# Joins on VectorE alone with three units in the ramp, table loads placed ahead, and the up projection scaled in place in PSUM

### Which function is being tuned?

```python
h = rmsnorm(x, norm_mix_pre)
x = x + rmsnorm(hybrid_mixer(h, ...), norm_mix_post)      # ends in @ w_out
h = rmsnorm(x, norm_xa_pre)
q = h @ w_q;  k, v = split(rmsnorm(mem) @ w_kv)           # float32 throughout
x = x + rmsnorm(softmax(q k^T / 16) v @ w_o, norm_xa_post)
h = rmsnorm(x, norm_ffn_pre)
z = causal_dwconv(h @ w_up)                               # 1024 -> 2 * 2816, 3 taps
g, up = split(z)
x = x + rmsnorm((gelu(g) * up) @ w_down, norm_ffn_post)
```

### Which lines change?

- `Join`: GpSimd no longer takes blocks 2, 4 and 7; VectorE does all eight, with the low halves between them and one more weight cast after block 3. The inverse root and the restoring of x come later, and the pairs of squares are added only once all low halves are there.
- The ramp carries a third unit from block 4 on, two of its blocks a step.
- At an eviction the cast of the next weight unit comes ahead of it; in the attention the factor is turned and the first softmax started before query 4; dummy activations (`table`) place ScalarE's loads of function tables; two casts of the down projection come ahead of the last gate; weights of the up projection are cast one unit sooner.
- The up projection's values are scaled in place in PSUM; `z` is gone, and a bank is free only after its taps.

```diff
-    def on_vector(self, dve):   # stretch/add on blocks of its own, GpSimd on (2, 4, 7)
+    def join(self, dve, k):
+        self.nc.vector.tensor_tensor(self.x[:, k], self.x[:, k], self.root_of, ALU.mult).then_inc(self.stretched, 1)
+        dve.wait_ge(self.stretched, k + 1)
+        self.nc.vector.tensor_tensor(self.y[:, k], self.x[:, k], self.y[:, k], ALU.add).then_inc(self.joined, 1)
...
+    def on_vector(self, dve, W, upto):
         dve.wait_ge(self.rooted, 1)
         dve.wait_ge(self.copied, KD)
+        for k in range(KD + 1):
+            if k < KD:
+                self.join(dve, k)
+            if k >= 1:
+                self.rest(dve, k - 1)
+            if k == 3:
+                W.lo(dve, upto)
+
+    def invert(self, dve):
         self.nc.vector.reciprocal(self.inverse, self.root_of).then_inc(self.inverted, 1)
...
     def on_pool(self, pool):
+        pool.wait_ge(self.h_lo, KD)
         for k in range(0, KD, 2):
             pool.wait_ge(self.again, k + 2)
             self.nc.gpsimd.tensor_tensor(self.sq[:, k], self.sq[:, k], self.sq[:, k + 1], ALU.add).then_inc(self.paired, 1)
+        pool.wait_ge(self.rooted, 1)
+        self.nc.gpsimd.tensor_tensor(self.square_of, self.root_of, self.root_of, ALU.mult).then_inc(self.root_squared, 1)
+
+    def restore(self, pool):
         pool.wait_ge(self.inverted, 1)
-        pool.wait_ge(self.joined[0], len(self.mine[0]))
+        pool.wait_ge(self.joined, KD)
         for k in range(KD):
             self.nc.gpsimd.tensor_tensor(self.x[:, k], self.y[:, k], self.inverse, ALU.mult).then_inc(self.restored, 1)
...
+                def table(function):
+                    nc.scalar.activation(first[:, :], C["eps"][:, :], function)
...
                 J1.root(act)
+                W.hi(act, QUERY + 3)
                 J1.cast(act)
...
                 J1.factor_root(act)
+                table(ACT.Exp)
                 query(3)
+                exponent(0)
                 query(4)
-                exponent(0)
...
                 exponent(3)
+                table(ACT.Sqrt)
                 W.hi(act, BACK + 3)
...
                 J2.root(act)
+                W.hi(act, UP + 3)
                 J2.cast(act)
...
                 J2.factor_root(act)
+                table(ACT.Gelu_apprx_tanh)
                 for i in range(FT):
                     for half in range(2):
                         u = 2 * i + half
-                        W.hi(act, UP + u + 3)
+                        W.hi(act, UP + u + 4)
...
-                        nc.scalar.activation(c[:, i % 2, half], z[:, i % 2, half, HALO:], ACT.Identity,
+                        nc.scalar.activation(c[:, i % 2, half], up_bank(u)[:, HALO:], ACT.Identity,
...
                 gelu(FT - 1)
+                table(ACT.Sqrt)
                 cast(FT - 1)
...
                 for n in range(KD):
+                    W.lo(dve, OUT + n + 3)
                     J1.evict(dve, PS[:, n % 2, 0:T], n)
-                    W.lo(dve, OUT + n + 3)
...
                 J1.floor(dve, PS[:, 6])
+                J1.factor_invert(dve)
                 query(3)
-                J1.factor_invert(dve)
-                query(4)
                 scale()
                 peaks(0)
                 normalize(0)
+                query(4)
+                p_rest(0)
                 query(5)
-                p_rest(0)
+                J1.invert(dve)
...
-                    W.lo(dve, min(BACK + n + 3, UP + 2))
-                J2.on_vector(dve)
+                J2.on_vector(dve, W, UP + 3)
...
                 def even(u):
-                    nc.vector.tensor_tensor(z[:, i % 2, half], up_bank(u), J2.factor, ALU.mult).then_inc(zed, 1)
+                    nc.vector.tensor_tensor(up_bank(u), up_bank(u), J2.factor, ALU.mult).then_inc(zed, 1)
...
-                        nc.vector.scalar_tensor_tensor(out=c[:, i % 2, half], in0=z[:, i % 2, half, j:j + OWN],
+                        nc.vector.scalar_tensor_tensor(out=c[:, i % 2, half], in0=up_bank(2 * i + half)[:, j:j + OWN],
...
+                    if i == FT - 4:
+                        J2.invert(dve)
+                for u in range(2):
+                    W.one(dve, nc.vector, DOWN + u)
                 gate(FT - 1)
                 rest(FT - 1)
...
-                def first_two(J, bank, freed):
+                def first_three(J, bank, freed):
...
                     for k in range(KD):
                         pe.wait_ge(J.h_lo, k + 1)
+                        tile(0, k)
+                        tile(1, k)
+                        if k == KD // 2:
+                            units.append(W.unit(pe, P))
+                        if k >= KD // 2:
+                            tile(2, 2 * k - KD)
+                            tile(2, 2 * k - KD + 1)
...
-                first_two(J1, query_bank, lambda: J1.freed(pe, KD))
-                query(2)
+                first_three(J1, query_bank, lambda: J1.freed(pe, KD))
+                query(3)
                 J1.average_again(pe, PS[:, 6])
-                query(3)
                 score(0)
+                turn_factor()
                 query(4)
-                turn_factor()
...
                     if u >= 6:
-                        pe.wait_ge(zed, u - 5)
+                        pe.wait_ge(u_taps if u % 2 else g_taps, HALO * ((u - 6) // 2 + 1))
...
-                    if u == 2:
+                    if u == 3:
                         J2.average_again(pe, PS[:, 7])
```

More of the change, by code:

```diff
@@ L1302 @@
 class Join:
-    ON_POOL = (2, 4, 7)
     def __init__(self, nc, S, C, tag, bank, sq, R, y, x, post, gain, hi, lo):
@@ L1317, in __init__ @@
         self.copied, self.squared, self.averaged, self.rooted = sem("copied"), sem("squared"), sem("averaged"), sem("rooted")
-        self.stretched, self.joined = (sem("stretched"), sem("pool_stretched")), (sem("joined"), sem("pool_joined"))
+        self.stretched, self.joined = sem("stretched"), sem("joined")
         self.h_hi, self.h_lo, self.again, self.paired = sem("h_hi"), sem("h_lo"), sem("again"), sem("paired")
@@ L1322, in __init__ @@
             sem("summed"), sem("floored"), sem("factor_rooted"), sem("factored"))
-        self.mine = [[k for k in range(KD) if k not in self.ON_POOL], list(self.ON_POOL)]
     def evict(self, dve, bank, k):
@@ L1358, in rest @@
                                             in1=f32(self.hi[:, k]), op0=ALU.mult, op1=ALU.subtract).then_inc(self.h_lo, 1)
-    def on_vector(self, dve):
+    def on_vector(self, dve, W, upto):
         dve.wait_ge(self.rooted, 1)
         dve.wait_ge(self.copied, KD)
[L1363 to L1371, removed]
+        for k in range(KD + 1):
[6 more added lines that the diff above has]
+    def invert(self, dve):
         self.nc.vector.reciprocal(self.inverse, self.root_of).then_inc(self.inverted, 1)
     def on_pool(self, pool):
[L1375 to L1380, removed]
+        pool.wait_ge(self.h_lo, KD)
         for k in range(0, KD, 2):
@@ L1390, in cast @@
         for k in range(KD):
-            on = int(k in self.ON_POOL)
-            act.wait_ge(self.joined[on], self.mine[on].index(k) + 1)
+            act.wait_ge(self.joined, k + 1)
             self.nc.scalar.activation(self.hi[:, k], self.y[:, k], ACT.Copy, scale=column(self.C, self.gain, k)).then_inc(self.h_hi, 1)
@@ L1445, in after_attention @@
             "qh", "ql", "oh", "ol", "pr", "ph", "pl", "a", "b", "h", "yg", "ah", "al", "c"))
-        z = M["z"]
         keep, before = S.sb("keep", [P, NC]), S.sb("before", [P, LT, NC - 1])
         peak, total, scales = S.sb("peak", [P, 2, TN]), S.sb("total", [P, 2, TN]), S.sb("scales", [P, 2, TN])
+        first = S.sb("first", [P, 1])
         lru_in, keep_in, yg_in, sg_in, x_in = sem("lru_in"), sem("keep_in"), sem("yg_in"), sem("sg_in"), sem("x_in")
@@ L1658, in _ @@
                 for n in range(KD):
+                    W.lo(dve, OUT + n + 3)
                     J1.evict(dve, PS[:, n % 2, 0:T], n)
-                    W.lo(dve, OUT + n + 3)
                 dve.wait_ge(x_in, 16)
-                J1.on_vector(dve)
+                J1.on_vector(dve, W, QUERY + 3)
                 def query(n):
@@ L1743, in _ @@
                         dve.wait_ge(J1.restored, KD)
+                    W.lo(dve, BACK + n + 3)
                     J2.evict(dve, PS[:, n % 2, 0:T], n)
-                    W.lo(dve, min(BACK + n + 3, UP + 2))
-                J2.on_vector(dve)
+                J2.on_vector(dve, W, UP + 3)
                 def low(u):
@@ L1753, in even @@
                 def even(u):
-                    i, half = u // 2, u % 2
                     dve.wait_ge(W.used, UP + u + 1)
-                    nc.vector.tensor_tensor(z[:, i % 2, half], up_bank(u), J2.factor, ALU.mult).then_inc(zed, 1)
+                    nc.vector.tensor_tensor(up_bank(u), up_bank(u), J2.factor, ALU.mult).then_inc(zed, 1)
                 def taps(i, half):
@@ L1796, in _ @@
                 for n in range(KD):
```

(33 more changed lines are left out.)

### What does the profiler show before the change?

The page is one execution under the profiler, slowest core; times in us unless marked ns, Lnnn a source line. Parts: engine busy times, 40 slices in busy tenths (PEclk is TensorE's granted clock), DMA queues, the critical chain, the costliest instruction groups (busy, mean ns, idle before and its releaser), DMA issues. The chain is left out here.

```text
span 937.4 us, 17983 instructions; the slowest of 8 cores (925.3 to 937.4 us)
## 1 busy us (share of the span) xinstructions
PE 813.8 (87%) x5676; PEld 760.3 (81%) x5676; DVE 629.5 (67%) x981; ACT 492.9 (53%) x904; POOL 278.2 (30%) x376
## 2 busy tenths in 40 slices
PE   2797879999999999999787889788966999997993
PEld 0796769798989897979677779677956999997993
DVE  3873347778787878787876385846477877875443
ACT  4673146575757575748468354534445555553330
POOL 0120035263636363636423000600063344330002
PEclk9987989999999999999789989779977888887997
DMA  6660020102010101011203364322322444454531
GB/s 185 212 181 29 12 69 1 46 1 69 1 46 2 46 2 46 2 46 69 64 6 136 89 205 144 104 68 69 113 89 81 169 163 175 159 183 147 163 93 45
DMA packets 32538, 82.74 MB, mean 88 GB/s; under 512 B 3504, under 2 KB 16560, under 8 KB 32448
## 3 DMA queue, kind: packets, MB, share of 16 engines
q1 hardware_dynamic: 32256, 81.07, 26.9%
q0 software_dynamic: 192, 0.53, 0.1%
HBM read 79.49 MB, written 2.11 MB: 87 GB/s over the span
## 5 line engine op out<-in xcount | busy, mean ns | idle before, releaser
L167 PE MATMUL PS<-blk_h_hi,all_res_whi 128*128 128x258 f32 x480 | 149.4, 311 | 25.6 <-DVE blk_h_lo L1357 13.0
L168 PE MATMUL PS<-blk_h_lo,all_res_whi 128*128 128x258 f32 x480 | 146.2, 305 | 0.0
L169 PE MATMUL PS<-blk_h_hi,all_res_wlo 128*128 128x258 f32 x480 | 145.9, 304 | 0.0
L140 ACT ACTIVATE all_res_whi<-all_res_raw 128x1024 fp32r<-128x1024 f32 (+1 forms) x100 | 109.9, 1101 | 35.6 <-PE PS L169 33.4
L167 PEld LDWEIGHTS PS<-blk_h_hi,all_res_whi 128*128 128x128 f32 x480 | 104.1, 217 | 28.3 <-issue 28.0
L1090 DVE TENSOR_TENSOR_SCAN sb_stick<-sb_leave,sb_start 128x514 f32<-128x514 f32 (+1 forms) x71 | 93.0, 1310 | 21.9 <-ACT sb_leave L997 17.1
L168 PEld LDWEIGHTS PS<-blk_h_lo,all_res_whi 128*128 128x128 f32 x480 | 104.6, 218 | 0.2
L169 PEld LDWEIGHTS PS<-blk_h_hi,all_res_wlo 128*128 128x128 f32 x480 | 104.2, 217 | 0.0
L902 POOL COPY sb_left<-sb_stick 128x2 f32<-128x2 f32 (+1 forms) x71 | 17.6, 248 | 210.7 <-DVE sb_stick L1090 210.7
L167 PE MATMUL PS<-all_h_h,all_res_kw_hi 128*128 128x256 f32 x256 | 75.7, 296 | 1.2 <-ACT sb_u L948 1.2
L154 POOL TENSOR_TENSOR all_res_wlo<-all_res_raw,all_res_whi 128x1024 fp32r<-128x1024 f32 x20 | 50.5, 2526 | 80.9 <-ACT all_res_whi L140 80.9
(11 more groups left out here) (335 smaller groups left out, 2564.3 us busy)
## 6 DMA issues: line engine op xcount, KB each, us to landing
all_res_raw<-w_up SPq DMA_DIRECT2D x44, 512.0 KB, 3.7
all_res_raw<-w_down SPq DMA_DIRECT2D x16, 704.0 KB, 4.5
all_res_raw<-w_kv SPq DMA_DIRECT2D x16, 512.0 KB, 3.7
all_x_x<-xT SPq DMA_DIRECT2D x7, 1024.0 KB, 5.4
all_res_raw<-w_out SPq DMA_DIRECT2D x8, 512.0 KB, 4.3
all_res_raw<-w_q SPq DMA_DIRECT2D x8, 512.0 KB, 4.0
all_res_raw<-w_o SPq DMA_DIRECT2D x8, 512.0 KB, 3.3
own_x<-xT SPq DMA_DIRECT2D x8, 192.0 KB, 7.0
```

The lines of the kernel that those rows point to most:

```text
L140: self.nc.scalar.activation(hi, self.raw[u % self.RAW][:, 0:n], ACT.Copy).then_inc(self.hi_ready, 1)
L167: nc.tensor.matmul(out, wh, xh, start=start, stop=False)
L168: nc.tensor.matmul(out, wh, xl, start=False, stop=False)
L169: return nc.tensor.matmul(out, wl, xh, start=False, stop=stop)
```

### How long did it take before?

| | |
|---|---|
| median of 3 runs | 937.1 us (935.63 to 937.16) |
| the profiled execution's own time | 938.98 us |
| span of its slowest core (the one read here) | 937.4 us |
| TensorE / VectorE / ScalarE / GpSimd busy | 87% / 67% / 53% / 30% |
| granted TensorE clock, this core | 0.908 |

### Did it help?

The kernel now needs 1.5% more time.

| | before | after |
|---|---|---|
| median | 936.75 us | 951.99 us |
| ratio | | 1.0151, 95% interval 1.0133 to 1.0168 |
| span of the profiled core | 937.4 us (core 1) | 950.3 us (core 6) |

A forecast was written before the change was run, and what follows sets the result against it. The prediction took TensorE and its pauses to set the end behind the attention. Gains of 6.5, 1.5, 5, 2 and 1.28 us made about 16 us, less 2 to 3 us: 923.5 us, range 917 to 930 us.

The forecast's parts named there:

- a gain of 5 us at the start of the up projection: Third unit and start of the up projection: about 5 us out of ramp and 8.1 us wait, weights cast one step sooner.
- The early cast shortens the wait of 8.1 us at the start of the up projection: Start of the up projection: TensorE's 8.1 us wait for GpSimd's weight casts shrinks, within a term of about 5 us.
- TensorE is busy without a gap in the up projection, so nothing there shortens: Up projection: TensorE has no gap and the clock of 0.81 is already low, so savings lie only at the joints.
- The third unit inside the ramp saves about 3 us of products in each join: Joins: the third unit, some 3 us of products and a cast, is done inside the ramp.
- the wait for the fourth unit's cast: First join: with the third unit done earlier, the fourth must wait about 1.5 us for its cast.
- VectorE alone is as fast in the joins as the two engines: Joins: VectorE alone needs about 1.35 us a block; eight blocks with one weight cast end about when they do now.
- The first softmax no longer stops TensorE: Attention: with the Exp table loaded ahead, no stop at the first softmax; first join and attention together about 6.5 us.
- the 2 to 3 us that it took off: Deduction from about 16 us of gains, for a lower clock and for GpSimd's restoring products running beside the softmax.
- The lower clock that it took off in the same term: Output and down projections: with fewer pauses their clocks, 1.00 and 0.89, may be granted lower; within 2 to 3 us.
- Table loads and the down projection: Table loads of 1.28 us leave the second join's chain and the end; the down projection's start gains 2 of 6.0 us.
- some 11 us: Joins and attention 6.5 and 1.5 us, table loads 1.3 us, start of the down projection 2 us.
- The way to the other side that was named: Up projection: PSUM taps at 0.9 us for 0.595 would make VectorE bind it, about 941 us; slower: 0.03.

### Why was the prediction wrong?

**The main cause: weights cast one unit sooner.** The prediction booked this as part of a gain of 5 us at the start of the up projection. It is what made the kernel slower. With that one line undone the kernel took 930.5 us in place of 952.0 us, and with the up projection's values in SBUF as well the same line made 965.0 us out of 940.0 us. GpSimd's cast of a weight unit waits for ScalarE's high half and for VectorE's cast of the unit before. With the high half ready early, it starts when VectorE's cast ends, runs 2.4 us beside VectorE's taps, and catches the subtraction that makes the gated block's low half: 1982 ns in the median in place of 419. VectorE's loop over two units grows from 6.26 to 6.92 us, and TensorE's waits for weights cast by VectorE grow from 7.6 us in two to 24.4 us in 18. With nothing else changed than the place of that subtraction in VectorE's order, the kernel took 935.5 us; that accounts for 16.5 of the 21.5 us. The other 5 us are not settled; the up projection with the subtraction moved takes 132.7 to 136.5 us, and 129.7 to 131.3 us with the later cast. ScalarE is a candidate, untested: with the subtraction moved and the cast still early, its high halves waited 26 to 28 us between 735 and 820 us for a slot or for the load of the weights (on three cores looked at), and its taps stand behind them; with the later cast these waits were at most 0.9 us.

The Trainium skill, "SBUF — State Buffer", section "SBUF: two separate sides", says that VectorE and GpSimd share a pair of SBUF ports, that an instruction of VectorE with two SBUF inputs needs it against a GpSimd instruction that reads SBUF, and that who starts first has it for the whole instruction. The traces agree: the subtraction ended 0.28 us after GpSimd's cast, taps with one operand in PSUM took 1.07 us for two beside the same cast, and when the operands were put back into SBUF the taps took 3.02 us.

**The early cast shortens the wait of 8.1 us at the start of the up projection.** It did not: TensorE's long wait there was 7.8 us before and 8.1 us after. In the changed kernel the next high half stands in ScalarE's order behind the first last tap, and that tap needs the factor: tap at 715.67 us, high half at 716.14, GpSimd's cast at 717.33, TensorE again at 719.82. The factor itself came later, as the average now lies behind the fourth unit. With the early cast undone the wait was 10.3 us, so the line is worth some 2 us there, against its loss in the loop.

**TensorE is busy without a gap in the up projection, so nothing there shortens.** This was read from one core, where the clock was 0.81. On another core of the same profile the loop was already VectorE's: 6.26 us a pair, TensorE busy 38.39 of 40 us at clock 1.00, waiting for GpSimd's casts. There was something to win, and scaling in place won it: with the later cast it brought the loop to 5.78 us and the up projection from 141.5 to 143.1 us to 129.7 to 131.3 us; with z in SBUF and the rest of the change in place the kernel took 940.0 us, with values in PSUM 930.5 us. The prediction had seen that taps on PSUM escape GpSimd (they took 482 ns in the mean for 595), but booked it only for the start.

**The third unit inside the ramp saves about 3 us of products in each join.** It costs. With two units in the ramps and the average right behind the third, the kernel took 922.8 us in place of 930.5 us. The prediction filled idle time of an engine that ran at half its clock: 11 matmuls in 2 us at 0.50, 18 or 19 at 1.00. With the third unit in the ramp, its first unit's values were taken 15.7 us after the root in place of 13.4 us, all three weight slots were full until then, and the average, on which the factor and all behind it hang, came a unit later. The forecast had the wait for the fourth unit's cast (1.5 us; it was 2.2) but neither the clock nor the later average. The clock is some 3 us of the first join: three cores that ran it at 1.00 took 20.4 us from root to average, five at 0.73 to 0.79 took 23.1 to 23.4 us.

**VectorE alone is as fast in the joins as the two engines.** Right: the last low half began 12.4 us after the start of the root, for 13.1 us with the two engines, and one more weight cast lies within. With two units in the ramp as before and the rest of the join changed, root to average fell from 19.0 to 16.2 to 16.7 us and from 20.4 to 17.7 to 18.0 us. Part of that is the inverse root (1.75 us), which no longer stands between the low halves and the next casts; the parts were not run alone.

**The first softmax no longer stops TensorE.** Right for the first head (4.2 us of wait became 1.0 us) and no gain: the wait for the second head's probabilities grew to 3.5 us. VectorE made the inverse root (1.75 us) just ahead of that head's maxima, and GpSimd's restoring products ran beside its softmax. With the inverse root moved behind the last softmax, and the restoring products with it, the kernel took 926.6 us in place of 930.5 us. The prediction had named the restoring products beside the softmax, within the 2 to 3 us that it took off, but not the inverse root. The lower clock that it took off in the same term did not come: in 50 us of the down projection the cores were granted 0.98 to 1.00 after, 0.85 to 1.00 before.

**Table loads and the down projection.** The loads left the chain as forecast. The wait at the start of the down projection did not shrink with the change (6.2 us on core 6, for 6.3 us), where 2 us had been forecast. With the early cast undone it was 4.5 us, so the late loop of VectorE, which ends that wait, seems to have taken the gain. With both of the changes to the loop of the up projection undone, the kernel took 940.0 us, 1.0014 (0.9994 to 1.0033) of the kernel before: the joins, the attention, the table loads and the start of the down projection, forecast at some 11 us, gave together nothing that can be measured.

**The way to the other side that was named** (taps on PSUM at 0.9 us) did not happen: they took 0.48 us. The instruction that was slowed was one that the change did not touch.

### What carries over to other kernels?

When two engines share an SBUF port, look at who starts first: when the long cast's start moved from 0.1 us behind a short subtraction to 0.7 us ahead of it, the subtraction went from 0.42 us to 1.98 us, and a cast that is ready "sooner" can be the worst shift. Place VectorE's instructions with two SBUF operands away from GpSimd's, or give them an operand in PSUM. Before filling a ramp with more products, look at the clock in it and at what waits for the engine at its end. And read a loop on a core of each die before calling it bound.

### What did the runs show of the hardware that was not expected?

- The block is whole, not a share: a subtraction of 0.42 us took up to 2.28 us beside a cast of 2.40 us.
- The clock of TensorE differed between the dies in one profile of the kernel before: 0.81 with no gap on core 1, 1.00 on core 6 with short gaps. With the early cast undone, all eight cores ran 745 to 825 us at 1.00, with TensorE busy 79.0 to 79.9 of 80 us. What sets it is open.
- The same instructions of the first join took 20.4 us on three cores, at a clock of 1.00, and 23.1 to 23.4 us on five, at 0.73 to 0.79, in one execution. TensorE waited nearly alike on all eight (3.8 to 4.7 us for low halves, 2.2 us ahead of the fourth unit); why the clock rose early on three cores is open.
